# Layer one's direct expert weights: f32 staging with conversion by ScalarE and VectorE in place of a converting DMA

## Chip, cores and metric

The kernel runs on all 8 cores of one Trainium2 chip. Each core works on one of the 8 sequences of the batch, with all weights, and the cores exchange nothing. The metric is the device time in microseconds of the slowest core.

## What is computed

Each core carries h, 2048 positions by 1024 features, through two layers. A layer adds a token mixer (layer index 0: a causal Conformer convolution; index 1: block-sparse attention), then a hierarchical mixture of experts, then a gated per-layer embedding. The mixture is where the change lies:

```python
g_w, g_idx = lax.top_k(softmax(xf @ w_group + b_group), 1)          # one of 4 groups
e_w, e_idx = lax.top_k(softmax(logits of that group), 2)            # two of its 4 experts
for e in range(16):
    hdn = jax.nn.silu(xf @ w_gate[e]) * (xf @ w_up[e])              # 1024 -> 512
    y = y + combine[:, e:e + 1] * (hdn @ w_down[e])                 # 512 -> 1024
```

The kernel works each expert on the positions that chose it alone. One expert's gate, up and down weights are 3 x 524,288 numbers: 6.3 MB in f32 and 3.15 MB in bf16. They come as f32 inputs `w_moe`, and TensorE takes them as bf16.

## The kernel before

**Stages.** Every engine has its own instruction stream, written out in Python with semaphore waits. The order is: convolution mixer, the front of the mixture (routing, lists of positions per expert), the expert stage of layer one, the gated embedding, the attention mixer, then the expert stage and embedding of layer two. In the code layer one has index `l == 0`.

**The expert stage.** `seqs[0]` gives the order of 18 positions: the 16 experts and two spares (`NE` and `NE + 1`), each of 128 columns, which take the rows that overflowed some expert's 384 columns; the routing decides at run time whose weights a spare uses. For each position TensorE (`pe_B`) does `gate_up(n)` (line 1222: 4 hidden chunks, each 8 matmuls for gate and 8 for up), then `trans(n + 1)` (line 1202: transposes of the next position's rows), then `down(n)` (line 1235). ScalarE (`act_B`) applies silu to the gate half of every chunk (line 1332), copies one third of the transposed rows (1319) and the upper half of each output tile (1342). VectorE (`dv_B`) multiplies by the up half (1726), copies the rest of the rows (1713) and the lower halves (1737). Eight PSUM banks go round among these.

**Where rows come from and go.** GpSimd (POOL, `pool_B`) gathers the rows of position n + 2 into `xt` (lines 951, 958, 961), and scatters the outputs of position n - 1 from `ysb` (four tiles) to `ysd` in DRAM (`pool_store_y`, 1009). These are indirect DMAs on POOL's software queue, q0 in the profile.

**Where weights come from.** `ring` holds three experts in bf16 (`NBR = 3` slots of 24,576 bytes in each partition). In layer one there are three sorts of positions:

- ten experts (6 to 15, `ND = 6`): during the convolution, `cast` had DMAs convert them to bf16 in DRAM (`w16`, line 565); in the stage SyncE (SP) loads them by plain DMAs on its hardware queue q1 (`sp_load_w`, line 905), 3 of 1 MB each;
- six direct experts (0 to 5, `direct`): POOL issues 3 DMAs on q0 that read f32 and write bf16 into the ring (`pool_own_w`, line 969);
- two spares: POOL issues 6 gathers, again from f32 to bf16 (`pool_spare_w`, line 989).

A slot is free when `down` of the expert three positions earlier is done. POOL takes its tasks in a fixed order: in turn n the gathers for n + 2, the scatters of n - 1, then the weights of n + 2 if these are direct or a spare.

## Time and profile before

| | us |
|---|---|
| three runs: lowest, median, highest | 1919.80, 1937.21, 2012.68 |
| the profiled execution | 1939.58 |
| its span, first to last instruction on the slowest core (core 1) | 1938.3 |
| spans of the 8 cores | 1881.7 to 1938.3 |

The span is divided into stages by the times at which TensorE changes lines: everything up to the first expert takes 425 us, the expert stage of layer one 425 to 765, embedding and attention 765 to 1510, the second expert stage and the last embedding the rest. "Busy" of TensorE is a sum over pipelined matmuls. The granted clock is given as a share of TensorE's 2.4 GHz; 0.5 is its lower level of 1.2 GHz. The DMA share is the mean busy share of the core's 16 DMA engines, and the GB/s are those of the bytes moved, in which a converting DMA counts with its bf16 output, as in the table of issues (1,024 KB for a third of an expert).

### The profile page before, as it was taken

Reading aid. Unit: us, or ns where it says so; the run is one execution under the profiler, and the core shown is the slowest. Engines: PE = TensorE matmul, PEld = TensorE weight load, DVE = VectorE, ACT = ScalarE, POOL = GpSimd, SP = SyncE. Lnnn points to the kernel's source line nnn. Section 1 sums busy time; section 2 is a strip of 40 time slices with the busy share of each in tenths; the row PEclk is TensorE's granted clock in tenths of the full one; section 3 lists DMA queues with packets and bytes.
Section 4 is the critical chain, followed back from the end, with each engine's and each line's share of the span. In section 5 each row is a group of like instructions: output and inputs, shape, how many; then the busy total and the mean of one; then the engine's idle time right before and its main releaser. Section 6 shows DMA issues by size and latency. Waiting matters only on the chain.

```text
span 1938.3 us, 34786 instructions; the slowest of 8 cores (1881.7 to 1938.3 us)
## 1 busy us (share of the span) xinstructions
PE 1611.8 (83%) x11562; PEld 929.6 (48%) x11562; DVE 899.1 (46%) x1755; ACT 819.3 (42%) x1334; POOL 522.7 (27%) x547
## 2 busy tenths in 40 slices
PE   5798878859988597888699999999886699796888
PEld 1344323435544354743355555656433365564743
DVE  2355757753433132476644444444347334232374
ACT  2342575512222122267567766666433122222263
POOL 1002035124235233554100100000001334443445
PEclk9899989979999799899889999999998799998899
DMA  8999999679999974939989999999002789597932
GB/s 158 183 111 110 127 111 111 111 232 241 225 238 213 227 257 105 319 86 127 115 109 118 131 115 116 117 113 131 5 22 98 257 296 337 182 342 202 286 128 109
DMA packets 75693, 320.99 MB, mean 166 GB/s; under 512 B 15747, under 2 KB 16387, under 8 KB 57328
## 3 DMA queue, kind: packets, MB, share of 16 engines
q0 software_dynamic: 56928, 261.29, 70.8%
q1 hardware_dynamic: 18000, 56.24, 8.7%
q8 instruction: 105, 1.72, 0.4%
q10 hardware_dynamic: 576, 1.05, 0.2%
q14 instruction: 84, 0.69, 0.2%
HBM read 410.23 MB, written 146.80 MB: 287 GB/s over the span
## 4 chain that ended last, share of the span: by engine, by line
PE 65%; DMA 9%; issue 9%; DVE 8%; ACT 6%; another core or an unknown queue 1%; POOL 1%; SPq 0%; DVEq 0%; ACTq 0%; POOLq 0%
PE ps L1222 13%; PE ps L1235 6%; PE ps L2325 5%; PE ps L638 4%; PE ps L2088 4%; DMA ysd<-ysb,r_yrow 4%; PE ps L2045 4%; PE ps L655 3%; PE ps L2444 3%; PE ps L2391 2%; PE ps L2349 2%; PE ps L2421 2%; DMA ring<-w_moe 2%; DMA h<-xT 2%; PE ps L2396 2%
## 5 line engine op out<-in xcount | busy, mean ns | idle before, releaser
L1222 PE MATMUL ps<-xTT,ring 128*128 128x384 bf16 (+15 forms) x2240 | 324.8, 305 | 61.7 <-DMA ring<-w_moe 23.2
L1222 PEld LDWEIGHTS ps<-xTT,ring 128*128 128x128 bf16 x2240 | 210.3, 100 | 176.5 <-issue 83.3
L2497 ACT ACTIVATE pt<-ps,cst_s 128x512 bf16<-128x512 f32 (+1 forms) x352 | 196.0, 587 | 89.9 <-PE ps L2396 54.2
L1726 DVE TENSOR_TENSOR hdn<-ps,sgs 128x384 bf16<-128x384 f32 (+15 forms) x140 | 66.6, 486 | 275.6 <-PE ps L1222 192.2
L565 POOL DMA_DIRECT2D w<-w_moe x78 | 40.5, 521 | 508.7 <-PE ps L2396 207.6
L1235 PE MATMUL ps<-ring,hdn 128*128 128x512 bf16 x736 | 164.7, 379 | 9.9 <-DVE hdn L1726 8.2
L1332 ACT ACTIVATE sgs<-ps 128x384 f32<-128x384 f32 (+15 forms) x140 | 59.1, 435 | 229.4 <-PE ps L1222 179.6
L2088 PE MATMUL ps<-xgC,wpg 128*128 128x512 bf16 x512 | 125.1, 389 | 14.0 <-DVE xgC L2165 14.0
L638 PE MATMUL ps<-xgA,w 128*128 128x512 bf16 x512 | 123.2, 396 | 8.9 <-DVE xgA L544 6.5
L2325 PE MATMUL ps<-xgD,wh 128*128 128x512 bf16 x512 | 123.7, 386 | 4.4 <-DVE qT L2534 3.6
L1009 POOL DMA_INDIRECT ysd<-ysb,r_yrow x89 | 89.5, 1006 | 135.5 <-ACT ysb L1342 78.5
L1342 ACT COPY ysb<-ps 128x512 f32<-128x512 f32 x92 | 53.8, 587 | 155.5 <-PE ps L1235 95.6
L2421 PE MATMUL ps<-vh,pt 128*128 128x129 bf16 x1088 | 113.0, 221 | 7.4 <-DVE pt L2593 5.2
L2015 POOL TENSOR_TENSOR h<-h,tc 128x512 f32<-128x512 f32 x64 | 93.8, 1470 | 93.2 <-DVE tc L2196 91.8
L1235 PEld LDWEIGHTS ps<-ring,hdn 128*128 128x128 bf16 x736 | 70.1, 98 | 91.4 <-issue 12.6
L1737 DVE COPY ysb<-ps 128x512 f32<-128x512 f32 x92 | 63.3, 691 | 105.3 <-PE ps L1235 61.3
L2391 PE MATMUL ps<-qT,kT 128*128 128x512 bf16 (+1 forms) x320 | 111.5, 351 | 0.7
L2421 PEld LDWEIGHTS ps<-vh,pt 128*128 128x128 bf16 x1088 | 82.3, 98 | 52.0 <-issue 15.5
L2045 PE MATMUL ps<-dgw,gb 128*128 128x128 f32 x512 | 68.4, 303 | 36.4 <-DMA gb<-ysd,slots 33.2
L958 POOL DMA_INDIRECT xt<-xr,r_tokl x40 | 39.3, 982 | 214.1 <-PE ps L1202 148.2
L638 PEld LDWEIGHTS ps<-xgA,w 128*128 128x128 bf16 x512 | 51.3, 100 | 79.1 <-issue 24.2
L2045 PEld LDWEIGHTS ps<-dgw,gb 128*128 128x128 f32 x512 | 68.0, 220 | 37.7 <-issue 37.4
(304 smaller groups left out, 2739.9 us busy)
## 6 DMA issues: line engine op xcount, KB each, us to landing
w<-w_moe POOLq DMA_DIRECT2D x78, 1024.0 KB, 28.5
ring<-w SPq DMA_DIRECT2D x30, 1024.0 KB
ring<-w_moe POOLq DMA_DIRECT2D x18, 1024.0 KB, 29.2
yT<-h SPq DMA_DIRECT2D x32, 256.0 KB
h<-xT SPq DMA_DIRECT2D x28, 256.0 KB, 13.0
wh<-w_qkv POOLq DMA_DIRECT2D x8, 768.0 KB, 18.9
xr<-xrow SPq DMA_DIRECT2D x20, 256.0 KB, 2.4
w<-w_pw POOLq DMA_DIRECT2D x8, 512.0 KB, 17.2
```

The costliest lines, as they stand in the source:

```text
L638: mm = T.matmul(PS[b][:], lhsT=w1[:, c, k, lo:lo + 128], rhs=xgA[:, k, tts(tt)], start=k == 0, stop=k == NC8 - 1)
L1009: G.indirect_dma_start(ysd, bass.IndirectOffsetOnAxis(yrow[:, a, e:e + 1], 0), ysb[:, i, :], None, bounds_check=last_y, oob_is_err=False). ...
L1222: mm = T.matmul(PS[b][:, 0:n], lhsT=wsl(l, e, j, k, hc * 128, 128), rhs=xTT[:, m % 2, k, 0:n], start=k == 0, stop=k == NC8 - 1)
L1235: mm = T.matmul(PS[b][:], lhsT=hdn[:, m % 2, hc, a * 128:(a + 1) * 128], rhs=wsl(l, e, 2, hc, q * 512, 512), start=hc == 0, stop=hc == 3)
L1726: V.tensor_tensor(out=hdn[:, mi % 2, hc, 0:n], in0=PS[psr.slot('gu', l, e, hc, 1)][:, 0:n], in1=sgs[:, sgsr.slot(l, e, hc), 0:n], op=ALU.m ...
L2015: G.tensor_tensor(out=h[:, co, tts(tt)], in0=h[:, co, tts(tt)], in1=tc_[:, tcr.slot(l, tt, co), :], op=ALU.add).then_inc(*po_h.up(l, tt, co))
L2045: mm = T.matmul(PS[b][:, c4 * 128:(c4 + 1) * 128], lhsT=gb[:, gbr.slot(l, i), k, c * 128:(c + 1) * 128], rhs=dgw[:, k, i, :], start=k == 0 ...
L2088: mm = T.matmul(PS[b][:], lhsT=wpg[:, k, co * 128:(co + 1) * 128], rhs=xgC[:, k, tts(tt)], start=k == 0, stop=k == NC8 - 1)
L2325: mm = T.matmul(PS[i][:], lhsT=wh[:, b, j, k, :], rhs=xgD[:, k, tts(tt)], start=k == 0, stop=k == NC8 - 1)
L2391: mm = T.matmul(PS[x][:, lo:TT], lhsT=kT_[:, b, kt * 128:(kt + 1) * 128], rhs=qT_[:, b, J * TT + lo:(J + 1) * TT], start=True, stop=not ma ...
L2421: mm = T.matmul(PS[xo[u // 2]][:, (u % 2) * VW:(u % 2 + 1) * VW], lhsT=pt_[:, s, u * 128:(u + 1) * 128], rhs=vh[:, b, kt, :], start=kt == ...
L2497: ex = A.activation(out=pt_[:, s, a:z], in_=PS[psr.slot('s', hh, i)][:, a:z], func=AF.Exp, bias=cst[:, CO['ab'] + hh * 17 + d:CO['ab'] + h ...
```

## The change

The ring has two slots in layer one (`ring0`, memory slots 1 and 2); the memory of slot 0 becomes `stg`, three buffers of 128x2048 f32, 1.05 MB each. Direct positions are now experts 0 to 5 and both spares. Their six chunks (0 to 3 gate and up, 4 and 5 down) pass through the three buffers: SP loads them as they are (`sp_stage`), or POOL gathers them for a spare (`pool_stage_spare`), and `to_bf16` converts them into the ring, ScalarE the chunks 0, 2, 4 and VectorE 1, 3, 5. During position n - 1 they convert for position n: chunks 0 and 1 after the second hidden chunk, 2 and 3 after the fourth, 4 and 5 after the output copies. A wait for a chunk stands in the stream of the engine that converts it. `pe_B` waits for chunks 2 and 3 ahead of `gate_up` and for 4 and 5 ahead of `down`. The order of the positions alternates between DRAM-converted and direct ones up to the last two, and the DRAM-converted experts are loaded as soon as `gate_up` of two positions earlier is done (their down part after that `down`). Layer two keeps its code.

```diff
+NST = 3
-        seqs = ([6, 7, 0, 8, 1, 9, 2, 10, 3, 11, NE, 4, 12, 5, NE + 1, 13, 14, 15],
+        seqs = ([6, 0, 7, 1, 8, 2, 9, 3, 10, NE, 11, 4, 12, NE + 1, 13, 5, 14, 15],
         def direct(l, e):
-            return l == 0 and e < ND
+            return l == 0 and (e < ND or e >= NE)
+        def sp_stage(e, lo=0, hi=6):
+            for k in range(lo, hi):
+                i, free = stgr.slot(0, e, k), stgr.free(0, e, k)
+                if free:
+                    Y.wait_ge(*free)
+                Y.dma_start(out=stg[:, i, :], in_=w_moe[0][e, :, k * 2048:(k + 1) * 2048]).then_inc(*d_st[i].up(0, e, k))
+        def pool_stage_spare(e):
+            for k in range(6):
...
+                G.indirect_dma_start(stg[:, i, :], None, w32_rows[0],
+                                     bass.IndirectOffsetOnAxis(ov0[:, 2 + k, e - NE:e - NE + 1], 0),
+                                     bounds_check=last_all, oob_is_err=False).then_inc(*d_sl[i].up(0, e, k))
+        def to_bf16(E, sig_, n, *chunks):
...
+            for k in chunks:
+                i = stgr.slot(0, e, k)
+                E.wait_ge(*(d_sl if e >= NE else d_st)[i].at(0, e, k))
+                if n >= 2:
+                    E.wait_ge(*pe_gu.at(0, seqs[0][n - 2], 3, 1))
...
+                if k >= 4 and ring0.free(0, e):
+                    E.wait_ge(*ring0.free(0, e))
+                copy = A.copy if E is A else V.tensor_copy
+                copy(out=ring[:, rslot(0, e), k * 2048:(k + 1) * 2048], in_=stg[:, i, :]).then_inc(*sig_.up(0, e, k))
+                stgr.done((0, e, k), sig_)
...
             for n in range(NEX):
                 if n + 2 < NEX:
                     pool_load_x(l, n + 2)
...
-                if n and n + 2 < NEX and direct(l, seq[n + 2]):
-                    pool_own_w(l, seq[n + 2])
-                if n + 2 < NEX and seq[n + 2] >= NE:
+                if l == 0 and n + 1 < NEX and seq[n + 1] >= NE:
+                    pool_stage_spare(seq[n + 1])
+                if l and n + 2 < NEX and seq[n + 2] >= NE:
                     pool_spare_w(l, seq[n + 2])
@@ gate_up
                 if direct(l, e):
-                    T.wait_ge(*d_own[e].at(l, 2))
+                    T.wait_ge(*act_wv.at(l, e, 2))
+                    T.wait_ge(*dv_wv.at(l, e, 3))
@@ act_B, after the silu of a hidden chunk
+                    if l == 0 and hc % 2:
+                        to_bf16(A, act_wv, mi + 1, hc - 1)
@@ dv_B, after the product of a hidden chunk
+                    if l == 0 and hc % 2:
+                        to_bf16(V, dv_wv, mi + 1, hc)
```

In the code behind the change the lines have moved: 1332 is 1370, 1319 is 1357, 1342 is 1382, 958 is 1004, 961 is 1007, 1009 is 1046, and the loads of `sp_load_w` stand at 914.

ScalarE before, at two regular positions of the stage (silu, row copy, output copies; `pe_gu` is raised by gate_up, `d_y` by the scatters):

```order
L1332 ACTIVATE sgs<-ps 128x384 [waits dv_hd,pe_gu] x4
L1319 COPY xTT<-ps 128x8x128 [waits pe_gu,pe_tx]
L1342 COPY ysb<-ps 128x512 [waits pe_dn]
L1342 COPY ysb<-ps 128x512 [waits d_y0,pe_dn]
L1342 COPY ysb<-ps 128x512 [waits d_y1,pe_dn]
L1332 ACTIVATE sgs<-ps 128x384 [waits dv_hd,pe_gu] x4
```

ScalarE after the change, at a position whose successor is direct:

```order
L1370 ACTIVATE sgs<-ps 128x384 [waits dv_hd,pe_gu] x2
L948 CAST ring<-stg 128x2048 [waits d_st0,pe_gu]
L1370 ACTIVATE sgs<-ps 128x384 [waits dv_hd,pe_gu] x2
L948 CAST ring<-stg 128x2048 [waits d_st2,pe_gu]
...
L948 CAST ring<-stg 128x2048 [waits d_st1,pe_gu,pe_dn]
L1370 ACTIVATE sgs<-ps 128x384 [waits dv_hd,pe_gu] x4
```

Three conversions stand among the silus and copies; each waits for a staging DMA (`d_st`), and the third and fourth silu stand behind the first of them.

POOL before, two turns of the stage from the fifth on:

```order
L958 DMA xt<-xr,r_tokl 128x1024 [waits pe_tx]
L961 DMA xt<-xr,r_tokx 128x1024 x2
L1009 DMA ysd<-ysb,r_yrow 4096x1024 [waits dv_ys,act_ys] x3
L969 DMA ring<-w_moe 128x4096 [waits pe_dn]
L969 DMA ring<-w_moe 128x4096 x2
L958 DMA xt<-xr,r_tokl 128x1024 [waits pe_tx]
L961 DMA xt<-xr,r_tokx 128x1024 x2
L1009 DMA ysd<-ysb,r_yrow 4096x1024 [waits dv_ys,act_ys] x3
```

POOL after the change, at the turn ahead of the first spare and the turn behind it:

```order
L1046 DMA ysd<-ysb,r_yrow 4096x1024 [waits dv_ys,act_ys] x3
L929 DMA stg<-w_moe,ov_80 128x2048 [waits dv_wv]
L929 DMA stg<-w_moe,ov_80 128x2048 [waits act_wv]
L929 DMA stg<-w_moe,ov_80 128x2048 [waits dv_wv]
L929 DMA stg<-w_moe,ov_80 128x2048 [waits act_wv]
L929 DMA stg<-w_moe,ov_80 128x2048 [waits dv_wv]
L929 DMA stg<-w_moe,ov_80 128x2048 [waits act_wv]
L1004 DMA xt<-xr,r_tokl 128x1024 [waits pe_tx]
L1007 DMA xt<-xr,r_tokx 128x1024 x2
```

The weight loads of line 969 are gone from POOL; what is left beside rows and outputs are the spares' six gathers, each waiting for a conversion (`act_wv`, `dv_wv`).

SP after the change, a direct expert and the DRAM-converted one behind it:

```order
L922 DMA stg<-w_moe 128x2048 [waits dv_wv]
L922 DMA stg<-w_moe 128x2048 [waits act_wv]
L922 DMA stg<-w_moe 128x2048 [waits dv_wv]
L922 DMA stg<-w_moe 128x2048 [waits act_wv]
L922 DMA stg<-w_moe 128x2048 [waits dv_wv]
L922 DMA stg<-w_moe 128x2048 [waits act_wv]
L914 DMA ring<-w_0 128x4096 [waits d_cast0_8,pe_gu]
L914 DMA ring<-w_0 128x4096
L914 DMA ring<-w_0 128x4096 [waits pe_dn]
```

SP's queue now carries both sorts of weights, in this order, and chunk 3 of a direct expert is issued only when its chunk 0 has been converted.

## Rows read from the trace of the kernel before

**Rows 1.** Head of the page: granted clock and DMA share in 40 slices.

```profile
PEclk9899989979999799899889999999998799998899
DMA  8999999679999974939989999999002789597932
```

**Rows 2.** Stretches of the slowest core: busy us (x) per engine, clock, DMA share, GB/s.

```profile
0.00:425.00 425.00, 326.27 (x2389) 143.70 (x2389) 234.00 (x324) 184.70 (x244) 84.48 (x96) 0.93 0.91 138
425.00:765.00 340.00, 295.56 (x1952) 172.45 (x1952) 105.22 (x212) 79.02 (x139) 120.15 (x131) 0.94 0.88 218
765.00:940.00 175.00, 137.81 (x728) 79.89 (x728) 107.25 (x140) 92.73 (x139) 90.22 (x82) 0.90 0.79 164
```

**Rows 3.** Waits of the slowest core in 425:765: waited for, us, times, longest.

```profile
DVE ysb L1737 <- DMA ysd<-ysb,r_yrow: 39.8, 8, 12.5
...
ACT ysb L1342 <- DMA ysd<-ysb,r_yrow: 37.2, 8, 11.7
...
PE ps L1222 <- DMA ring<-w_moe: 23.2, 2, 21.9
...
PE ps L1222 <- DVE ysb L1737: 10.3, 3, 4.6
PE ps L1202 <- DMA xt<-xr,r_tokl: 9.3, 1, 9.3
```

**Rows 4.** Timeline of TensorE: start, us, what, idle before and its end.

```profile
481.70 10.56 PE L1222 MATMUL ps<-xTT,ring 128*128 128x384 bf16 x64
492.10 1.50 PE L1202 MATMUL ps<-idb,xt 128*128 128x128 bf16 x24
493.44 5.34 PE L1235 MATMUL ps<-ring,hdn 128*128 128x512 bf16 x24
498.62 5.36 PE L1222 MATMUL ps<-xTT,ring 128*128 128x384 bf16 x32
506.93 7.04 PE L1222 MATMUL ps<-xTT,ring 128*128 128x384 bf16 x32 [2.94 <-DVE ysb L1737]
...
547.19 7.93 PE L1222 MATMUL ps<-xTT,ring 128*128 128x384 bf16 x32 [4.59 <-DVE ysb L1737]
...
625.70 1.89 PE L1235 MATMUL ps<-ring,hdn 128*128 128x512 bf16 x8
649.45 13.20 PE L1222 MATMUL ps<-xTT,ring 128*128 128x384 bf16 x64 [21.86 <-DMA ring<-w_moe]
```

**Rows 5.** Timeline of POOL: the last two direct loads ahead of the longest stall.

```profile
608.99 1.70 POOL L969 DMA_DIRECT2D ring<-w_moe  x3
...
631.52 1.70 POOL L969 DMA_DIRECT2D ring<-w_moe  x3
```

**Rows 6.** DMA issues by line: count, KB each, median us from issue to landing.

```profile
w<-w_moe POOLq DMA_DIRECT2D x78, 1024.0 KB, 28.5
...
ring<-w_moe POOLq DMA_DIRECT2D x18, 1024.0 KB, 29.2
...
xr<-xrow SPq DMA_DIRECT2D x20, 256.0 KB, 2.4
```

**Rows 7.** Short stretches: 428:438 the converting load alone, 453:463 and 500:508 plain transfers.

```profile
428.00:438.00 10.00, 8.99 (x44) 4.91 (x45) 1.76 (x3) 2.67 (x5) 3.06 (x3) 0.75 1.00 160
453.00:463.00 10.00, 10.00 (x74) 6.02 (x72) 4.66 (x8) 2.93 (x5) 2.04 (x2) 1.00 1.01 382
500.00:508.00 8.00, 5.06 (x32) 2.88 (x31) 1.36 (x3) 1.28 (x3) 0.37 (x1) 1.00 0.98 387
```

**Rows 8.** Groups by form, ScalarE and VectorE: count, busy us, mean ns.

```profile
L756 ACT ACTIVATE glu<-xgA 128x2048 bf16<-128x2048 bf16 x7 | 13.4, 1910 | 0.8 <-DVE xgA L822 0.3
...
L1737 DVE COPY ysb<-ps 128x512 f32<-128x512 f32 x92 | 63.3, 691 | 105.3 <-PE ps L1235 61.3 <-DMA ysd<-ysb,r_yrow 39.8 <-issue 4.1
L1713 DVE COPY xTT<-ps 128x1024 bf16<-128x1024 bf16 x60 | 40.7, 687 | 25.3 <-remote 12.0 <-PE ps L1202 7.0 <-issue 6.3
...
L2303 DVE CAST oh<-cst_s 128x1024 bf16<-128x1024 f32 x1 | 0.6, 628 | 0.0
```

More of the change, by code:

```diff
@@ L893, in bc, with sp_load_w @@
             return ap.unsqueeze(2).to_broadcast([128, 16, n])
-        def sp_load_w(l, n):
-            seq, NEX = seqs[l], len(seqs[l])
-            e = seq[n]
-            i, free = ringr.take(l, e) if n >= NBR else (ringr.slot(l, e), ringr.free(l, e))
-            if e >= NE or direct(l, e):
-                return
-            if free:
-                Y.wait_ge(*free)
-            for j in range(3):
-                Y.wait_ge(*d_cast0[e].at(2))
-                Y.dma_start(out=ring[:, i, j * NIN:(j + 1) * NIN],
-                            in_=w16[l][e - (0 if l else ND), :, j * NIN:(j + 1) * NIN]).then_inc(*d_ring[i].up(l, e, j))
+        def sp_load_w(n):
+            e = seqs[0][n]
+            i = ring0.slot(0, e)
+            for j in range(3):
+                if j == 0:
+                    Y.wait_ge(*d_cast0[e].at(2))
+                    if n >= 2:
+                        Y.wait_ge(*pe_gu.at(0, seqs[0][n - 2], 3, 1))
+                if j == 2 and ring0.free(0, e):
+                    Y.wait_ge(*ring0.free(0, e))
+                Y.dma_start(out=ring[:, 1 + i, j * NIN:(j + 1) * NIN],
+                            in_=w16[0][e - ND, :, j * NIN:(j + 1) * NIN]).then_inc(*(d_rdn if j == 2 else d_ring)[i].up(0, e, j))
@@ new lines, in to_bf16 @@
+        def to_bf16(E, sig_, n, *chunks):
+            e = seqs[0][n] if n < len(seqs[0]) else None
+            if e is None or not direct(0, e):
+                return
+            for k in chunks:
+                i = stgr.slot(0, e, k)
+                E.wait_ge(*(d_sl if e >= NE else d_st)[i].at(0, e, k))
+                if n >= 2:
+                    E.wait_ge(*pe_gu.at(0, seqs[0][n - 2], 3, 1))
+                elif k < 2:
+                    for x in xr_last(0):
+                        E.wait_ge(*d_xr[xr_slot(0, x)].at(0, x))
+                if k >= 4 and ring0.free(0, e):
[3 more added lines that the diff above has]
+                stgr.done((0, e, k), sig_)
@@ L921, in sp_B @@
                 return
-            for n in range(NBR):
-                ringr.take(l, seq[n])
+            for x in seq:
+                ring0.take(l, x)
+                for k in range(6) if direct(l, x) else ():
+                    stgr.take(l, x, k)
             sp_rows(l, 0)
@@ L962, in pool_load_x @@
                                          bounds_check=last_row, oob_is_err=False).then_inc(*d_xt[b].up(l, e, a))
-        def pool_own_w(l, e):
-            i, free = ringr.slot(l, e), ringr.free(l, e)
-            if free:
-                G.wait_ge(*free)
-            for j in range(3):
-                G.dma_start(out=ring[:, i, j * NIN:(j + 1) * NIN].rearrange("p (a n) -> p a n", n=2048),
-                            in_=w_moe[l][e, :, j * NIN:(j + 1) * NIN].rearrange("p (a n) -> p a n", n=2048)
-                            ).then_inc(*d_own[e].up(l, j))
         def pool_slot_w(l, n):
```

59 lines of the change are left out of this document (37 added, 22 removed).

## The prediction

> **What bounds the kernel now.** I read the head of the page first, then the stretches by stage, the waits of the expert stage, its timeline, and last the durations of single operations. In the head the DMA engines are busy at nine tenths almost from the start to the end of layer one's expert stage (up to slice 16 or so), while TensorE's granted clock is mostly at 9 [rows 1]. By stage, the expert stage of layer one is 340 us with TensorE busy for 295.56 at a mean clock of 0.94, and the DMA share is 0.88 [rows 2]. ScalarE is busy there for 79.02 us and VectorE for 105.22: both have more than 230 us free. So TensorE is the bound of the stage, but it stands still for some 44 us of it, and the transfers are close to being a second bound.
>
> The waits say where. TensorE's gate_up waits 23.2 us for a converting load into the ring, 21.9 of it in one piece, and 10.3 us in three pieces of up to 4.6 for VectorE's copy of an output tile [rows 3]. That copy itself waits: VectorE's and ScalarE's copies stand 39.8 and 37.2 us waiting for an earlier tile to be scattered [rows 3]. The scatters and the converting loads are issued by POOL on one queue, so a scatter stands behind 3 MB of weights. The timeline shows what an undisturbed position is: gate_up at 481.70, transposes at 492.10, down at 493.44, the next gate_up at 498.62, so 16.9 us; and a disturbed one, where gate_up resumes at 506.93 after 2.94 us of idle [rows 4]. The long stall comes behind the first spare: its down starts at 625.70, the next gate_up at 649.45 [rows 4]. The load it waits for was not issued late, at 608.99 [rows 5]; with a landing time of 29.2 us for one MB [rows 6] and the spare's gathers ahead of it, it landed after 40.
>
> A stall also costs clock. The 64 matmuls at 649.45 took 13.20 us against 10.56; 32 took 7.04 and 7.93 after the shorter stalls, against 5.36 [rows 4]. That is 2.6, 1.7 and 2.6, together 6.9 us.
>
> **What the transfers cost.** From 428 to 438 the DMA engines do nearly nothing but convert from f32 into the ring: 160 GB/s at a share of 1.00. In two stretches of plain transfers they move 382 and 387 GB/s at 1.01 and 0.98 [rows 7]. A direct expert is 3.15 MB in bf16, so 3.15 / 0.160 = 19.7 us of all engines; as f32 it is 6.29 MB, so 6.29 / 0.385 = 16.3 us. Over eight direct positions the change saves 8 x 3.4 = 27 us of DMA time: the twofold bytes eat most of the faster rate. The stage had 0.88 x 340 = 299 us of DMA work [rows 2]; 272 remain, below TensorE's 296 or so. A pair of positions (33.8 us of TensorE) needs 16.3 for the f32 weights, 8.2 for the bf16 ones and, for two times 256 rows (2 x 2048 / 16 positions an expert on average) of outputs (2.1 MB) and of inputs (1.05 MB), 8.2: 32.7 us in all. It just fits, and before it was 36.1, which did not.
>
> The Trainium skill ("HBM Reference", Specifications (TRN2)) gives each core of a pair an effective 358 GB/s when both stream. The rows do not agree for stretches of 8 to 10 us, with 382 and 387 GB/s on one of eight running cores [rows 7]; whether both cores of a pair were then at plain transfers they do not show. By 358 a direct expert would be 17.6 us, and the saving 17 us in place of 27; a pair would want 34.9 us.
>
> **The change part by part.**
>
> 1. *Direct loads leave POOL's queue.* Scatters and gathers no longer stand behind weights, and own experts no longer behind scatters. What it can give back is 23.2 + 10.3 = 33.5 us of stalls and the 6.9 us of clock: **-40.4 us** at most. What is late next is below.
>
> 2. *Conversions.* 24 on ScalarE and 24 on VectorE. The nearest row for ScalarE is 128x2048 from bf16, 1910 ns; for VectorE the cast 128x1024 from f32 in SBUF, 628 ns, so 1.26 us for 2048 columns [rows 8]; from PSUM 512 columns of f32 take 691, which would be 2.76, the upper end. So 24 x 1.91 = 46 us more on ScalarE and 24 x 1.26 = 30 us (up to 66) on VectorE. Both lie beside TensorE: a hidden chunk of gate_up takes 10.56 / 4 = 2.64 us, of which ScalarE uses some 0.5 for its silu; with a conversion of 1.91 it still keeps pace, as does VectorE. Their results are buffered in eight banks. I take **+2 us** for a product that comes late ahead of down (0 to 8).
>
> 3. *Chunk 3 of the six direct experts.* This is the new tight place. Count from the start of the gate_up of position n - 1. ScalarE has the silu of chunk 2 done at 4.4 and converts staging chunk 0 until 6.3; only then does SP issue chunk 3 into that buffer. A chunk is 1.05 MB, 2.7 us at 0.385, and a 256 KB plain DMA takes 2.4 us to land, 0.7 of it transfer [rows 6], so 1.7 us for the rest: it lands at about 11. VectorE has its last product at 11, converts until 12.2 and copies two row tiles (2 x 0.69 [rows 8]) until 13.6. The next gate_up is due at 16.9: slack 3.3 us. Behind VectorE's waiting conversion are queued the row copies, for which gate_up waits, and the output copies, which free the banks of down. Queues are nearly empty at that time, as the outputs of n - 2 and the bf16 weights have been moved by then. If a landing takes 4.5 us as here, the cost is 0; at 12 us it would be 4 per position. I take **+4 us** for all six (0 to 24).
>
> 4. *The two spares.* Their chunks come on POOL's queue, behind the scatters of n - 1 in turn n. Counting from the start of gate_up at the position ahead of the spare, the last scatter goes out at about 2 and the first chunk at 3, to land at 8. ScalarE was ready for it at 4.4, so the third silu moves from 6.9 to 10; chunk 3 lands at 17 and not 11, the row copy is done at 19, and gate_up of the spare starts at 19 in place of 17. The spare's gate_up, of 128 columns, gives chunks 4 and 5 too little cover: chunk 5 lands at 23, and its down starts at 25 instead of some 22. Then the direct expert two positions on is late too, as 6.3 MB for the spare come within 25 us beside 3.15 MB of bf16 and the chunks of that expert: 2 us. That is **+5 us** a spare, **+10** for both (4 to 24). Before the change the first spare was the place of the 21.9 us.
>
> 5. *Start of the stage.* The first gather of rows lands after 9.3 us [rows 3] of waiting, beside SP's second expert. Now three f32 chunks and the first expert go out before the last rows are stored, and should have landed. **0** (-1.5 to +1.5).
>
> 6. *Two slots for three.* A bf16 expert is issued when gate_up of two positions earlier ends, 22 us ahead of its use, and needs 8.2 us of transfer. The work that hides it is a down and a whole position. **0** (up to +3 a position if the queue ahead of it is 14 us long).
>
> The sum: -40.4 + 2 + 4 + 10 = **-24.4 us**. Against its own 1939.58 the profiled execution becomes 1915.2. That execution is 2.4 us above the median of three, 1937.21, so no shift is worth making; I say **1915**. Everything behind the stage follows TensorE and moves with it.
>
> **The rivals.**
>
> *All of it is got.* Chunks land early enough everywhere, also at the spares: 1939.6 - 40.4 = 1899. For: both converting engines have 230 us free. Against: the chain at the spares, which the order of POOL's stream makes nearly certain. Chance 0.15.
>
> *The transfers stay the bound.* Memory traffic is the same, as a converting DMA read f32 as well. In the stage 218 GB/s x 340 us = 74 MB were moved, with 8 x 3.15 = 25 MB more of reading behind the conversions: 99 MB, 292 GB/s. If DRAM and not the conversion set that pace, the stage stays at 340 us and the time near 1938. For: the DMA share of 1.00 at 160 GB/s is 320 GB/s of reading. Against: 382 and 387 GB/s were reached. Chance 0.17. The share of 358 that the skill's page on HBM gives lies between this and the forecast and would add about 6 us to it.
>
> *The staging chain becomes the bound*, the slower side. Chunk 3 of every direct position is issued in the middle of the gate_up ahead, and two engines stand in line for it. If a landing takes not 4.5 but 16 us, as 1 MB DMAs that queue do (28.5 and 29.2 us [rows 6]), a position loses 16 - 4.5 - 3.3 = 8 us, six of them 49, and the spares 12 each: -40 + 49 + 24 = +33, so 1972. The point from which the change loses is a landing of about 11 us. Against it: those 29 us were for three queued loads at 160 GB/s, and now no more than two MB are ahead. Chance 0.13.
>
> **How the numbers follow.** The forecast has 0.55. The range reaches up through the bound by transfers and into the first part of the staging case, and down past the full gain by some of the difference between runs (1919.80 and 1937.21, the lower two of three): 1886 to 1952. Faster by over 2% means below 1900.8: two thirds of the full gain's 0.15 and a little of the forecast, 0.14. Slower by over 2% means above 1978: half of the staging case, 0.07. Within 2% is the rest, 0.79. About 2% is what a measurement of this kernel can tell from no change, so the gain that I forecast, 1.3%, may not show as one.
>
> **What would show it.** In the profile after: no wait of gate_up for a DMA into the ring, and copies of output tiles that wait for scatters for a few us only; conversions of 1.9 us on ScalarE and 1.3 on VectorE; positions 16.9 us apart save at the spares, where the position ahead and the spare together take some 5 us too long; a DMA share of about 0.85 at 280 GB/s or more in the stage; the stage about 24 us shorter. Step 3 is wrong if VectorE's conversions wait for staging DMAs and gate_up for VectorE at the own experts; the transfers are the bound if the DMA share is at 1.00 over whole pairs while the positions are 19 us apart. Step 2 is wrong if down waits for products by more than some 10 us in all.

## The result and the profile after

The changed kernel takes 1924.53 us (median of 20 runs, 1913.99 to 2072.07), the kernel before, on the same chips, 1930.83 (20 runs). The ratio is 0.9957, with a 95% interval of 0.9939 to 0.9975: by the ratio 8 us or 0.4% faster, within the 2% that would count as a change. These two medians and ranges take in executions in which half of the cores ran at a lower granted clock and the time was some per cent longer; the ratios, and every time that is given for an experiment below, leave those out. The forecast was 1915, 1.3% faster. The range held the time, but a third of the gain came, and the traces show that even this third did not come from where it was expected, the expert stage.

First the head of the page after, of its slowest core, 4: granted clock, DMA share and GB/s in 40 slices, two queues (packets, MB, share), and the traffic of the memory.

```profile
PEclk9899989979998989899889999999899699999899
DMA  8999999878999999767999999999601599998932
GB/s 153 181 108 109 125 110 109 132 204 261 318 306 313 312 301 283 187 233 95 117 117 113 117 124 116 115 114 109 99 5 66 177 309 342 336 314 238 312 137 110
...
q0 software_dynamic: 54336, 255.21, 68.9%
q1 hardware_dynamic: 23184, 93.99, 15.3%
...
HBM read 410.23 MB, written 146.80 MB: 289 GB/s over the span
```

The reader is to see two things. The DMA engines are as busy in layer one's expert stage (slices 9 to 15) as they were [rows 1], though now at 261 to 318 GB/s. And the last line: the page of before has the same 410.23 MB read and 146.80 MB written. Nothing was taken off the memory.

Core 1 is the one whose rows of before were shown, so the stage is compared there. Stretches (columns as in [rows 2]):

```profile
425.00:765.00 340.00, 297.63 (x1934) 176.00 (x1935) 127.88 (x234) 119.60 (x160) 112.24 (x113) 0.93 0.87 283
...
475.00:555.00 80.00, 68.02 (x425) 38.16 (x424) 34.91 (x87) 26.37 (x36) 24.62 (x24) 0.96 1.00 320
```

TensorE has 297.63 us of work in 340 us, before 295.56; the share of the DMA engines is 0.87, before 0.88 [rows 2]. In the middle of the stage they are full, at 1.00 over 80 us, and move 320 GB/s.

Waits of core 1 in 425:765 (us in total, times, longest), the first five of TensorE, then those on staging buffers and output tiles of the other engines:

```profile
PE ps L1273 <- DVE hdn L1768: 16.1, 8, 6.4
PE ps L1255 <- DVE xTT L1755: 10.6, 3, 5.0
PE ps L1232 <- DMA xt<-xr,r_tokl: 8.6, 1, 8.6
PE ps L1232 <- DVE hdn L1768: 8.2, 2, 6.5
PE ps L1273 <- DVE xTT L1755: 5.5, 3, 2.8
...
DVE ring L948 <- DMA stg<-w_moe: 49.4, 12, 6.1
DVE ring L948 <- DMA stg<-w_moe,ov: 25.4, 3, 10.5
...
DVE ysb L1781 <- DMA ysd<-ysb,r_yrow: 11.3, 5, 4.5
...
ACT ysb L1382 <- DMA ysd<-ysb,r_yrow: 19.8, 7, 4.6
...
ACT ring L948 <- DMA stg<-w_moe: 14.8, 6, 5.0
ACT ring L948 <- DMA stg<-w_moe,ov: 10.8, 3, 6.5
```

The waits of [rows 3] that were to go have gone: no gate_up waits for a load into the ring (23.2 before), and the copies of output tiles wait for scatters for 31 us instead of 77. But down, the transposes and gate_up now wait for VectorE for 40.4 us, and VectorE stands for 74.8 us in front of conversions whose staging buffer has not landed. VectorE's products and row copies are queued behind those conversions. The idle time has moved from one name to another.

In the timeline a position of an own expert reads so (start, us, what, idle before; core 1):

```profile
506.56 10.56 PE L1255 MATMUL ps<-xTT,ring 128*128 128x384 bf16 x64
516.96 1.50 PE L1232 MATMUL ps<-idb,xt 128*128 128x128 bf16 x24
521.15 4.48 PE L1273 MATMUL ps<-ring,hdn 128*128 128x512 bf16 x20 [2.68 <-DVE hdn L1768]
528.45 1.02 PE L1273 MATMUL ps<-ring,hdn 128*128 128x512 bf16 x4 [2.82 <-DVE xTT L1755]
529.31 12.24 PE L1255 MATMUL ps<-xTT,ring 128*128 128x384 bf16 x64
```

The conversions on ScalarE and VectorE that belong to it:

```profile
514.81 1.90 ACT L948 CAST ring<-stg 128x2048 bf16<-128x2048 f32 x1 [2.33 <-DMA stg<-w_moe]
518.63 1.23 DVE L948 CAST ring<-stg 128x2048 bf16<-128x2048 f32 x1 [3.98 <-DMA stg<-w_moe]
522.34 1.90 ACT L948 CAST ring<-stg 128x2048 bf16<-128x2048 f32 x1 [4.86 <-DMA stg<-w_moe]
526.48 1.23 DVE L948 CAST ring<-stg 128x2048 bf16<-128x2048 f32 x1 [5.69 <-DMA stg<-w_moe]
```

And SyncE's staging loads, the first of which, chunk 3, goes out as soon as ScalarE has converted chunk 0:

```profile
516.78 7.86 SPq L922 DMA_DIRECT2D stg<-w_moe  x3
```

The period is 22.7 us (506.56 to 529.31), not 16.9. The four conversions are those of chunks 0 to 3, and each ends a wait for a DMA. Step 3 had ScalarE's first one begin 4.4 us after gate_up; it began 8.25 us after it, because chunk 0 had not landed. Chunk 3 was issued at 516.78 and is converted from 526.48: it took some 9.7 us to land where the step had 4.5, and was there 19.9 us after the start, not 11. The staging loads lag behind TensorE from the first chunk on.

For the comparisons below I read two lengths from each timeline, on all eight cores, and give their means: the *expert stage* of layer one, from its first gate_up to the end of its last down, and the *attention*, from the first matmul of scores to the first of the output projection. Two executions of one kernel differ by 5 us in the stage and by 1 in the attention (the row with two values).

| kernel | expert stage | attention |
|---|---|---|
| before | 331.6 | 403.8 |
| after | 332.6 | 397.6 |
| new order alone | 333.4 | 404.0 |
| after, half of the own experts' f32 | 313.6 | 397.2 |
| after, staging filled from SBUF | 316.8 | 397.8 |
| after, spares straight into the ring | 331.9 | 396.2 |
| after, twelve chunks in six buffers | 336.2 | 398.2 |
| before, own experts as bf16 copies | 296.2 | 403.3 |
| before, 18 waits more | 330.6 | 401.0 |
| before, 36 waits more | 332.7 | 398.2 |
| after, 36 waits more, first and second run | 330.3, 335.6 | 396.1, 395.2 |
| before, layer two's conversions as copies | 328.1 | 395.5 |
| spares into the ring and 36 waits | 338.0 | 395.9 |

So the stage that the change rewrote gained nothing (+1.0), and the attention, which it does not touch, is 6.2 us shorter on the mean. There are two questions: what holds the stage at 332 us, and what the attention has to do with it.

The attention is not the whole difference between the two profiled executions. The mean of the eight spans falls by 14.1 us, from 1910.6 to 1896.5; 6.2 of it lie in the attention and 7.8 behind it (535.9 to 528.1). That last stretch took between 524.8 and 535.9 us in the profiles of all these kernels but the one filled from SBUF, and 525.5 and 534.0 in the two executions of one kernel, so one profile each does not tell whether the change shortens it.

### The profile page after: what moved, and what is told of

It reads as the page before. It is cut to its first block, busy times and chain, and to the rows that moved or that the text cites. A ratio compares the mean times of both kernels' runs of the same rounds, so it can differ in the third digit from the quotient of the medians.

```text
span 1924.8 us, 35031 instructions; the slowest of 8 cores (1874.3 to 1924.8 us)
## 1 busy us (share of the span) xinstructions
PE 1612.9 (84%) x11562; PEld 932.5 (48%) x11562; DVE 925.3 (48%) x1779; ACT 861.2 (45%) x1358; POOL 518.1 (27%) x529
## 3 DMA queue, kind: packets, MB, share of 16 engines
q10 hardware_dynamic: 576, 1.05, 0.2%
HBM read 410.23 MB, written 146.80 MB: 289 GB/s over the span
## 4 chain that ended last, share of the span: by engine, by line
PE 58%; DMA 17%; DVE 8%; issue 8%; ACT 7%; POOL 1%; SPq 0%; DVEq 0%; ACTq 0%; POOLq 0%
PE ps L1255 9%; PE ps L2371 5%; PE ps L1273 5%; PE ps L644 4%; PE ps L2134 4%; DMA stg<-w_moe 4%; DMA ring<-w,s_wix 4%; PE ps L661 3%; DMA stg<-w_moe,ov 3%; PE ps L2490 3%; PE ps L2091 3%; PE ps L2437 2%; PE ps L2395 2%; PE ps L2467 2%; PE ps L710 2%
## 5 line engine op out<-in xcount | busy, mean ns | idle before, releaser
L1255 PE MATMUL ps<-xTT,ring 128*128 128x384 bf16 (+15 forms) x2240 | 318.7, 306 | 23.9 <-DVE xTT L1755 12.5
L1273 PE MATMUL ps<-ring,hdn 128*128 128x512 bf16 x736 | 173.5, 392 | 28.5 <-DVE hdn L1768 20.3
L2134 PEld LDWEIGHTS ps<-xgC,wpg 128*128 128x128 bf16 x512 | 50.4, 99 | 72.4 <-issue 20.9
```

The source lines that it names most:

```text
L1255: mm = T.matmul(PS[b][:, 0:n], lhsT=wsl(l, e, j, k, hc * 128, 128), rhs=xTT[:, m % 2, k, 0:n], start=k == 0, stop=k == NC8 - 1)
L1273: mm = T.matmul(PS[b][:], lhsT=hdn[:, m % 2, hc, a * 128:(a + 1) * 128], rhs=wsl(l, e, 2, hc, q * 512, 512), start=hc == 0, stop=hc == 3)
L2134: mm = T.matmul(PS[b][:], lhsT=wpg[:, k, co * 128:(co + 1) * 128], rhs=xgC[:, k, tts(tt)], start=k == 0, stop=k == NC8 - 1)
```

## The experiments on the expert stage

Theory A: the bytes that the stage reads from memory set its pace, before and after. Theory B: chains set it, before the change in POOL's queue, after it in the staging buffers.

**The order alone.** The kernel before, with the new order of experts, and POOL waiting for four stores of rows that the old order had waited for elsewhere:

```
-        seqs = ([6, 7, 0, 8, 1, 9, 2, 10, 3, 11, NE, 4, 12, 5, NE + 1, 13, 14, 15],
+        seqs = ([6, 0, 7, 1, 8, 2, 9, 3, 10, NE, 11, 4, 12, NE + 1, 13, 5, 14, 15],
...
+                for i in range(4, 8):
+                    G.wait_ge(*d_xr[xr_slot(l, i)].at(l, i))
```

> The kernel before with nothing changed but the order of the 18 positions of layer one's expert stage (that of the changed kernel); three slots and converting DMAs stay, and POOL waits for four row stores ahead of its first direct load. If the order itself is worth something, the time moves by more than 0.3% towards the changed kernel's 0.9957 or away from it. If, as I think, the bytes and their pace decide, the time stays at 1931 within 6 us, a stall of some 20 us stays at the first spare, and TensorE still waits for converting loads into the ring.

Measured: ratio to before 1.0052 (1.0014 to 1.009); stage 333.4. The order by itself gives nothing. The half per cent that this kernel costs is not in the stage: in its profile the first gate_up begins 9.3 us later (435.5 us, before 426.2, mean of the cores). The waits that were added to POOL stand there; that they are the cause is likely and was not tested apart from the order.

**Half of the own experts' bytes.** The kernel after; the chunks of own experts, but for the first three, move 1024 of 2048 columns. Half of those weights are therefore what an earlier chunk left, and layer two's routing changes with the output, so only the stage is read.

```
+                w = 2048 if e == seqs[0][1] and k < NST else 1024
-                Y.dma_start(out=stg[:, i, :], in_=w_moe[0][e, :, k * 2048:(k + 1) * 2048])...
+                Y.dma_start(out=stg[:, i, 0:w], in_=w_moe[0][e, :, k * 2048:k * 2048 + w])...
```

> The changed kernel, but SP moves only the first half of each own expert's f32 chunk (1024 of 2048 columns; the first three chunks whole), so that the other half of the weights is stale; conversions, waits and order are untouched. Theory A, transfers at some 320 GB/s bound the regular positions: 18.4 MB less, 57 us of DMA time less, the positions ahead of own experts fall from 22-24 us to 17-18, the DMA share of 450:575 from 1.00 to about 0.75, the stage shrinks by 18 to 25 us and the time to about 1903; what stays is the spares' chain. Theory B, the chain conversion - issue - landing and engines standing in line behind a chunk: a landing gets shorter by 1.6 us of some 9, the stage by 4 to 8 us, the time to about 1918.

**The same bytes, not from memory.** The kernel after; the own experts' staging buffers are filled with as many bytes of `h`, from SBUF; SP waits for `h` to be complete ahead of the first of them. Their weights are so other numbers, and a path of layer two for overflowing tokens runs (the total, 2157.75 us, says nothing).

```
-                Y.dma_start(out=stg[:, i, :], in_=w_moe[0][e, :, k * 2048:(k + 1) * 2048])...
+                Y.dma_start(out=stg[:, i, :], in_=h[:, k, :])...
...
+            for c in range(NC8):
+                Y.wait_ge(*dv_h.at(l, NTT - 1, c))
```

> The changed kernel, but SP fills the staging buffers with the same number of bytes from h in SBUF instead of from DRAM (the own experts' weights are wrong numbers). If DRAM's pace, shared by two cores, sets the 315 to 335 GB/s of the stage, those transfers go at 400 GB/s or more, the positions ahead of own experts fall to 17-19 us and the time to about 1905. If the 16 DMA engines themselves set it, or the chain of conversion and issue, the GB/s and the positions stay as they are and the time stays at 1924 within 5 us.

Measured: 1906.54 and 1917.68 us in all (two runs) and a stage of 313.6 with half the bytes, a stage of 316.8 with the bytes from SBUF. Over the first eight positions the after kernel loses 19.9 us against 16.9 a position (mean of the cores); these two lose 2.6 and 2.8. The stretch 475:555 of core 1, with half the bytes and then from SBUF:

```profile
475.00:555.00 80.00, 80.00 (x520) 46.60 (x519) 43.48 (x101) 34.25 (x45) 30.07 (x28) 1.00 0.85 294
```

```profile
475.00:555.00 80.00, 80.00 (x533) 46.99 (x532) 44.22 (x102) 35.79 (x46) 31.15 (x28) 1.00 0.98 367
```

TensorE is busy for the whole 80 us in both. The second row is the decisive one: chunks, buffers, conversions, engines and the number of bytes are those of the kernel after, and the DMA engines move 367 GB/s where they moved 320 at a share of 1.00. Neither the chain of staging buffers nor the DMA engines was the limit at the own experts; reading from memory was. VectorE waits for those chunks for 16.9 us in all, before 49.4:

```profile
DVE ring L948 <- DMA stg<-w_moe,ov: 32.0, 5, 10.7
...
DVE ring L948 <- DMA stg<-h: 16.9, 12, 2.4
```

The same row shows what this does not cure: the spares. The first spare with the position ahead of it takes 19.7 us over the 24.7 of their matmuls here, 19.5 with half the bytes, 19.3 in the kernel after. That part is a chain, as step 4 had it, only longer.

**Finer chunks.** The kernel after with twelve chunks of 1024 columns in six buffers of half the size; the spares are still gathered in six pieces, each into a pair of buffers.

```
-NST = 3
+NST = 6
-        stg = at("stg", [128, NST, 2048], F32, ARENA)
+        stg = at("stg", [128, NST, 1024], F32, ARENA)
...
```

> The new kernel with twelve pieces of 1024 columns for a direct expert in six buffers (the same 24 KB per partition) in place of six of 2048 in three; the spares are still gathered in six pieces, each into a pair of buffers. A piece can now be asked for when half as much has been converted, 1.0 us of ScalarE in place of 1.9. Theory A (bytes bound the positions of the own experts): their pace stays at about 19 us and the stage at 332 to 334 us mean of the cores; the time is within 4 us of the new kernel's 1924. Theory B (the chain of staging buffer, conversion and next load bounds them): they come to 17 to 18 us and the stage to about 322, the time to about 1914. Against both: 24 conversions more on each of ScalarE and VectorE, with a fixed cost of perhaps 0.1 us each, could cost 1 to 3 us.

Measured: ratio 0.9981 (0.9937 to 1.0025), stage 336.2, the first eight positions 21.6 us too long. These are theory A's numbers: finer chunks do not shorten the stage.

**The spares without the chain.** The kernel after, but the two spares come by converting gathers straight into the ring: four pieces once gate_up of two positions earlier is over, two once its down is.

```
-            return l == 0 and (e < ND or e >= NE)
+            return l == 0 and e < ND
...
-                    pool_stage_spare(seq[n + 1])
+                    pool_spare_direct(n + 1, 4, 6)
+                if l == 0 and n + 2 < NEX and seq[n + 2] >= NE:
+                    pool_spare_direct(n + 2, 0, 4)
```

> The changed kernel with the two spares alone taken back to six converting gathers each straight into the ring (four once gate_up of two positions earlier is done, two after its down); own experts are staged as changed. Theory: the spares' chain on POOL (chunk 3 issued after a conversion, ScalarE and VectorE standing in line) costs some 27 us over an undisturbed 24.7 us for position and spare, twice; the gathers need 13 us for gate and up with 23 us of cover, so the two pairs fall from 44 and 32 us to 30 and 27 and the time to about 1908. Rival: these positions are bound by bytes like the others, then the time stays at 1924 within 5 us.

Measured: ratio 0.9884 (0.9827 to 0.9942), the lowest of the kernels that compute all of it and were timed more than once. But its stage is 331.9 us. The two spares with the positions ahead lose 18.9 us instead of 25.7, and the four positions behind them take up the difference: together they lose 7.3 us, in the kernel after 1.0. TensorE's longest wait on core 1 in that stretch is now

```profile
PE ps L1277 <- DMA ring<-w_moe,ov: 16.5, 1, 16.5
```

POOL issued the last of these gathers at 593.42 us and TensorE went on at 625.48; from 600 to 630 the DMA engines stood at a share of 0.99 to 1.01. Take the chain away and full DMA engines are behind it. The gathers convert on the way, so this run does not say whether the conversion or the bytes fill them. By the ratios this kernel is some 14 us below the kernel after; the stage holds 0.7 of it and the attention 1.4, the intervals touch, and the same kernel with 36 waits more, below, does not repeat it. I don't claim it.

**The kernel before without the f32.** Its queue, order, slots and scatters are kept, but POOL's loads of own experts read bf16 copies of other experts. Those experts compute with other weights; again only the stage is read.

```
+            G.wait_ge(*d_cast0[e + ND].at(2))
...
-                            in_=w_moe[l][e, :, j * NIN:(j + 1) * NIN]...
+                            in_=w16[l][e, :, j * NIN:(j + 1) * NIN]...
```

> The kernel before, but POOL's loads of layer one's six own experts behind the first two read a bf16 copy of another expert from scratch, 3.1 MB in place of 6.3 MB of f32; the own experts' numbers are so another expert's, and the routing of layer two changes with them, so the stage of layer one is what is read. Queue, order, slots and scatters are as before. Theory A (bytes out of memory set the pace of the stage, before the change as well as after it, and not the order in POOL's queue): the stage falls from 332 us (mean of the cores) to about 314, as it did when half the columns were left out of the new kernel. Theory B (weights and scatters in one queue cost the kernel before its stalls, as my prediction had it): the stage stays above 325, as scatters still stand behind weights; a load of 8 us in place of 20 in front of them would leave a part of it, so 325 and not 332. A value between 318 and 325 says that both have a share.

Measured: 1880.48 us (ratio 0.9764, 0.9696 to 0.9833), and a stage of 296.2 us, where theory A had said 314 and B over 325. Both were too high: 35 us are gone in a kernel that still sends scatters behind weights on one queue. TensorE's waits and those of the output copies, core 1, 425:765:

```profile
PE ps L1223 <- DMA ring<-w: 5.4, 1, 5.4
PE ps L1236 <- DVE hdn L1727: 1.9, 3, 0.9
...
DVE ysb L1738 <- PE ps L1236: 38.4, 49, 1.4
...
ACT ysb L1343 <- PE ps L1236: 64.7, 50, 3.6
```

Not one copy waits for a scatter in the expert stage; before they waited for 39.8 and 37.2 us [rows 3]. This edit takes away the bytes, the DMA engines' conversion and a load of 20 us at the head of POOL's queue together, so alone it does not say which. The kernel after has neither that conversion of own experts nor that load, and no shorter stage, which leaves the bytes; but it has two slots for three and the spares' chain in their place, so this is an argument and not a test. The row of the kernel before for the same 80 us of core 1 supports it:

```profile
475.00:555.00 80.00, 72.47 (x452) 41.27 (x450) 30.40 (x83) 18.32 (x32) 27.61 (x30) 0.94 0.94 231
```

Six converting loads of 1.05 MB of bf16 were issued in it, each of which reads 1.05 MB more than it writes. As an estimate from this row, 18.5 + 6.3 = 24.8 MB in 80 us are 310 GB/s at a share of 0.94: the pace of the kernel after, before any change. What no run here did is to empty POOL's queue in the kernel before and leave the rest as it is.

## The experiments on the attention

The attention's rows on core 3 before (start, us, what, idle before): the first scores, one pause, and the first output projection.

```profile
979.57 1.16 PE L2391 MATMUL ps<-qT,kT 128*128 128x512 bf16 x3
...
1028.00 0.94 PE L2349 MATMUL ps<-wh,xgD 128*128 128x128 bf16 x14 [0.95 <-issue]
...
1386.82 13.39 PE L2444 MATMUL ps<-ao,wo 128*128 128x512 bf16 x50 [0.69 <-DVE ao L2598]
```

That is 407.2 us. "issue" means that TensorE waited for nothing that the profile shows. On this core there are six such pauses over 0.5 us, 52 to 106 us apart, five of them at L2349:

```profile
PE ps L2349 <- issue: 5.4, 5, 1.6
PE ps L2396 <- issue: 2.1, 1, 2.1
```

The kernel after has 2.4 us of them on that core, at the same statement. The operations and their durations are the same. What differs ahead of the attention on TensorE is its number of instructions: some 34 more waits in the expert stage. Theory A: the place in TensorE's stream decides where pauses fall. Theory B: something else of the change (tiles, traffic) does it.

```
-                T.wait_ge(*dv_hd.at(l, e, 3))
+                for _ in range(1 if l else 3):
+                    T.wait_ge(*dv_hd.at(l, e, 3))
```

This is the kernel before with each wait at the start of down in layer one written three times, 36 waits more that never last.

> The kernel before with 36 waits more on TensorE in layer one's expert stage, all for a value that the wait ahead of them has already seen. Nothing else is changed, no wait lasts. In the profiles so far the stretch from the first scores to the first output projection of the attention takes 404 us in the kernel before and in the one with only the new order, and 396 to 398 in all four that have the new kernel's staging waits on TensorE (some 34 more). Theory A (where an instruction stands in TensorE's stream decides where its pauses of 1 to 2 us without a releaser fall): the stretch falls to 396 to 398 here too, and the whole to about 1932. Theory B (it has to do with the memory traffic, or with what lies where in SBUF): 404, as before, and the whole stays within 3 us of the kernel before.

Measured: attention 398.2 us, from 403.8. The whole took 1919.66 and 1932.22 us (two runs; before, in the same rounds, 1925.13): too few to show a gain of the whole. Core 3:

```profile
973.71 0.65 PE L2392 MATMUL ps<-qT,kT 128*128 128x512 bf16 x3
...
1368.19 29.47 PE L2445 MATMUL ps<-ao,wo 128*128 128x512 bf16 x128 [0.65 <-DVE ao L2599]
```

394.5 us, and the pauses of that core have shrunk from 7.5 to 0.3 us:

```profile
PE ps L2350 <- issue: 0.3, 1, 0.3
```

36 instructions that do nothing give 5.6 of the 6.2 us that the change gave in the attention. The pauses are only half of that. Those over 0.15 us, summed and averaged over the eight cores, fall from 5.7 us before to 2.9 with 36 waits (2.8 in the kernel after). Most of the rest is in the time for which a matmul is under way, 367.7 us before and 365.6 here, though the matmuls are the same; why is open.

Then 18 such waits, and 36 on top of the kernel after:

> The kernel before with 18 satisfied waits more on TensorE in layer one's expert stage, in place of the 36 that took its attention stretch from 404 to 398 us. If pauses fall where a block of TensorE's instructions begins, their places move with every instruction that is added, and the stretch is some value between 396 and 405, not proportional to the number: I expect 401, with the pauses at other places than either. If the waits themselves were what helps (more of them, less), it is halfway, 401, with pauses at the same places as before and half as long. So the places tell, more than the sum.

> The new kernel with 36 satisfied waits more on TensorE in layer one's expert stage, so about 70 more than the kernel before. Theory A (the place in TensorE's stream decides, and it is chance where it lands): the attention stretch can go back to 400 to 405, and at the least moves by over 1 us from its 397.6. Theory B (the new kernel's attention is faster for a reason of its own, such as where its tiles lie): it stays at 397 to 398.

Measured: 401.0 us with 18, and the pauses of core 3 are at other statements (3.0 us in three at L2392, 1.0 at L2397, in place of the statement that was L2349); 396.1 with 36 on top, with none left on core 3 of over 0.2 us. The second moved by 1.5 us and downward, not back up. That TensorE's instructions ahead of the attention decide is shown. Whether it is their place or their number is not: with 0, 18, some 34 (the change), 36 and some 70 waits more the attention takes 403.8, 401.0, 397.6, 398.2 and 396.1 us, which is close to a steady fall with the number. What speaks for the place is that the pauses moved.

Why are there pauses at all? The page counts the queues by which instructions come. For core 3 in 1000:1300, before (packets, MB, share):

```profile
q0 software_dynamic: 5785, 34.55, 97.0%
q8 instruction: 23, 0.38, 0.6%
q14 instruction: 16, 0.13, 0.2%
```

The queues of kind "instruction" move bytes while the kernel runs, on the same DMA engines that POOL's conversions of layer two's weights keep full. So the kernel before, with these 48 conversions replaced by plain bf16 copies of layer one's converted experts (layer two's experts compute with other weights; its routing does not depend on them):

```
+            if l:
+                G.wait_ge(*d_cast0[max(e, ND)].at(2))
-                        in_=w_moe[l][e, :, j * NIN:(j + 1) * NIN]...
+                        in_=(w16[0][max(e - ND, 0)] if l else w_moe[l][e])[:, j * NIN:(j + 1) * NIN]...
```

> The kernel before, but its 48 conversions of layer two's expert weights (f32 in, bf16 out, from DRAM to DRAM, which run from layer one's combine through the attention at a DMA share near 1.00) are plain bf16 copies of layer one's: 6.3 MB moved each way for an expert in place of 9.4, and with less work for the DMA engines. Layer two's experts so compute with other weights; its routing does not depend on them. TensorE's stream is the same but for nothing. Theory A (the pauses of TensorE without a releaser are its instructions coming late through DMA engines that conversions keep full): they go or shrink below 0.5 us, and the attention stretch falls from 404 to 397 or less. Theory B (they have nothing to do with the traffic): the stretch stays at 403 to 404, with the pauses where they were.

Measured: attention 395.5 us, whole 1904.46 (one run), and no pause on cores 1 and 3 at all, on no core more than 0.4 us in sum. The stretch 1000:1300 of core 3, before and then with copies:

```profile
1000.00:1300.00 300.00, 277.28 (x2539) 181.71 (x2538) 140.89 (x423) 211.62 (x382) 22.52 (x43) 1.00 0.98 117
```

```profile
1000.00:1300.00 300.00, 281.62 (x2522) 182.80 (x2519) 148.05 (x431) 219.03 (x383) 22.53 (x43) 1.00 0.49 127
```

With the DMA engines at 0.49 instead of 0.98 these pauses are gone, and no wait had to be added. That they need the conversions' traffic is shown by this run. My explanation, that TensorE's next instructions come late through full DMA engines, and that a pause shows where TensorE has nothing queued, is argued from the queues and from the moving places; it is not shown.

**Timed together.** The kernel after with 36 waits, and the variant with spares into the ring and 36 waits, five rounds each:

> The new kernel with 36 satisfied waits, timed now (one profile of it had the attention stretch at 396.1 us and no pauses left). Theory A (waits that move TensorE's stream take the pauses away): its median lies 1 to 3 us below that of the new kernel, 1924.5, and 7 to 11 below the kernel before, a ratio of 0.9945 to 0.9965. Theory B (what one profile shows is lost in the slowest core's own variation): 1924 to 1927.

> The candidate: the new kernel with the spares gathered by converting gathers straight into the ring, ahead of the scatters, and the 36 satisfied waits. The spares' variant alone took 1918.8 with four pauses of 0.8 to 1.0 us left in core 1's attention stretch. If these go, 1916 to 1919, ratio to the kernel before 0.989 to 0.993; if the waits bring pauses at other places, 1920 to 1924. In neither case does the stage of layer one come below 328 us, as the bytes of it are the same.

Measured: 1921.40 us, ratio 0.9949 (0.9911 to 0.9987), and 1921.70, ratio 0.994 (0.9895 to 0.9984), beside 1933.26 for the kernel before. The first ratio lies where theory A had put it, but its interval holds theory B's times as well. The second came out above the 1916 to 1919 that I had expected from two effects, of which one (the spares) had not been in the stage. Its stage was 338.0 us in this execution, above the 328 that I gave as the floor. Against the ratio of the kernel after, 0.9957, neither is another kernel. The time is that of the slowest of eight cores, and their stages differ by 10 to 28 us within an execution, so 2 us of pauses drown in it. No version here beats the change by more than the intervals.

## Why the prediction was right and wrong

- **What bounds the kernel now** was half right. "The transfers are close to being a second bound" should have read: are the first. With the own experts' halved in the kernel before the stage is 296 us.
- **What the transfers cost** is where it went wrong. The rate of 385 GB/s came from two stretches of 8 and 10 us [rows 7]. Over 80 us the engines move 320 at a share of 1.00. By that a direct expert of 6.29 MB costs 19.7 us, exactly what the converting load cost, the saving is 0 in place of 27, and the pair of positions that "just fits" 33.8 us with 32.7 wants 39.3 (12.6 MB at 320 GB/s); the first eight positions took 2 x 16.9 + 19.9 / 4 = 38.8 a pair. By the 358 GB/s of the Trainium skill ("HBM Reference", Specifications (TRN2)) the prediction put the pair at 34.9, which says that it does not fit; the prediction named that number and put it aside for two bursts. (Its own 12.6 MB at 358 are 35.2.) The measured 315 to 320, with writes among the reads, lie below the page's figure, and its direction was right.
- **Step 1**, -40.4: the waits named there went and the time did not come back. The prediction's cause, the order in POOL's queue, does not explain that; bytes that come late, seen through POOL's queue, do. For the kernel before this is argued, as said above; for the kernel after the run with SBUF shows it. A stall whose cause is a full resource comes back under another name when the queue is changed; it came back as VectorE's waits for staging buffers.
- **Step 2**: the conversions took 1898 and 1242 ns in the groups by form on core 1, against 1.91 and 1.26 taken from [rows 8]: right. The sign that the prediction gave for being wrong did appear, as down waits for products for 16.1 us on core 1. But with the chunks from SBUF and the same conversions TensorE is busy for the whole 80 us at the own experts, so the conversions themselves are hidden there; what came late was the chunks.
- **Step 3**, +4, range to +24: 19.9 us over the first eight positions, toward the end of the range (the kernel before loses 12.7 there). The rule for being wrong held: VectorE waited for staging DMAs and gate_up for VectorE. But the mechanism was not the chain that the step describes, since from SBUF the same chain costs 2.8.
- **Step 4**, +10, range to +24: 25.7 us (19.3 and 6.4). The mechanism was right, the size just beyond the range's end; behind the chain stood full DMA engines, which took its place once it was gone.
- **Steps 5 and 6**, 0 and 0: TensorE's first wait is 8.6 us, before 9.3, and on no core do gate_up or down wait for a bf16 load. Right.
- **"Everything behind the stage follows TensorE and moves with it"** was wrong: the attention is 6.2 us shorter behind a stage that is not. That is most of the measured 8 us in size; that it is their source is not shown, since the stretch behind the attention varies by more than that.

Of the rivals, "the transfers stay the bound" (0.17, near 1938) is what happened in the stage: +1.0 us. The evidence for it was in the prediction: "Memory traffic is the same", and the converting load's 320 GB/s of reading, which is the very pace that the kernel after keeps. Against it stood only the two bursts. Of the signs, a share of about 0.85 at 280 GB/s came (0.87 at 283) though the 24 us did not; it is a mean over the stage and could not tell the cases apart. The sign of the rival, 1.00 over whole pairs, came too. The time came out between the rival's and the forecast's, and what shortened the kernel was nothing that any of the cases had. That the forecast's time came within 1% is luck, and a range of 1886 to 1952 holds no change at all as well.

## What to carry to other kernels

- Before you price a change of transfers, compare the bytes that the memory reads and writes, not those that land. If they are the same and the DMA share is near 1.00, expect little, whoever converts. A rate for a whole stage has to be read from stretches as long as the stage's pattern, here two positions; the best 10 us of it are no rate.
- To ask whether a load is late by its chain or by memory, fill the same buffers with the same bytes from SBUF. It takes a few lines.
- A stage that a change does not touch can become some us shorter because the instruction stream ahead of it has changed. Add some idle waits to the kernel before, and see how much of the gain they give.

## What was not expected of the hardware

- Plain loads that share the memory with scatters and gathers move 320 GB/s a core over 80 us, with eight cores at work; the same with SBUF as their source 367 GB/s at a share of 0.98.
- TensorE pauses for up to 2.1 us without a releaser while the DMA engines are full, 7.5 us in some 400 on one core, and for at most 0.4 us in sum when their share is 0.49. The Trainium skill ("Trainium Architecture — The Big Picture", The software stack) has the streams loaded into the engines when the program is loaded; the queues of the trace move 0.38 and 0.13 MB of instructions in 300 us of the run, so here the measurement decides.
- 36 satisfied waits on TensorE, 200 us and more ahead of it, made the attention 5.6 us shorter.
